# A hybrid inference layer on one core: three-matmul projection steps between the scores, ScalarE's queue reordered, gates loaded sooner, the last norm's work divided anew

### Which function is being tuned?

```python
def ffn_step(h, g, b, wg, wu, wd):
    return layer_norm(ALPHA * h + 0.5 * swiglu(h, wg, wu, wd), g, b)
...
    att..., rec..., (bg, ga, gb) = split(h @ w_in)          # the projection, 5448 columns
...
    logits = jnp.einsum('bqhd,bsd->bqhs', qi, ki).astype(jnp.float32) * (IDX_DIM ** -0.5)
    score = jnp.einsum('bqhs,bqh->bqs', jax.nn.relu(logits), wi.astype(jnp.float32))
...
    logf = jnp.log(lbh + (1.0 - lbh) * jax.nn.sigmoid(fx))
    kk = (1.0 - lbh) * jax.nn.sigmoid(-fx)
...
    mixed = (jax.nn.sigmoid(ga) * (oa @ wa) + jax.nn.sigmoid(gb) * (ob @ wb)) @ wo
    return layer_norm(ALPHA * h + mixed, ln_g, ln_b)
...
        hp = ffn_step(hp, ln1_g[l], ln1_b[l], ffn1_wg[l], ffn1_wu[l], ffn1_wd[l])
        (q, k, v, qi, ki, wi), rec, gates = mixer_inputs(hp, w_in[l], lb_all[l])
        oa = attend_prompt(q, qi, wi, k, v, ki)
        orec, Sp = recur_prompt(*rec)
        hp = mixer_output(hp, oa, orec, gates, g_norm[l], w_a_proj[l], w_b_proj[l], w_out[l], ln2_g[l], ln2_b[l])
        hp = ffn_step(hp, ln3_g[l], ln3_b[l], ffn2_wg[l], ffn2_wu[l], ffn2_wd[l])
```

### Which lines change?

Six things are done in different stages. Projection chunks between scores are cut into steps of three matmuls. The first chunks of the tail come after two quarters of eight, not after all eight; the sigmoids and logarithms of the decay are spread over four projection tiles. In both networks' beginnings ScalarE's heads, Silus and splits stand in another order, and VectorE and TensorE wait for halves of a piece. The gates' loads in the mixer output stand ahead of weight loads. In the last norm six tiles instead of four are turned inside the last loop; ScalarE takes the moments of tiles 1 and 3 (by sums of Copy and Square), GpSimd adds tile 0's beta, VectorE multiplies tile 7 by gamma.

```diff
                               self.plain_operand(self.x_hi, piece, half).bitcast(F32), ALU.subtract).then_inc(self.plain_lo, 1)
     def plain(self, pe, u, x):
 
         piece, j = divmod(x, 2)
-        if u == 0 and j == 0:
-            pe.wait_ge(self.plain_lo, 2 * piece + 2)
-        if piece == 0:
-            pe.wait_ge(self.wlo_done, 4 * u + 2 * j + 2)
         if x >= 4:
             pe.wait_ge((self.silu_done, self.prod_done)[u], x - 3)
         out = self.ps[4 * u + x % 4][:, 0:PW]
         for half in range(2):
             idx = 4 * u + 2 * j + half
+            if u == 0 and j == 0:
+                pe.wait_ge(self.plain_lo, 2 * piece + half + 1)
+            if piece == 0:
+                pe.wait_ge(self.wlo_done, idx + 1)
             hi, lo = self.operand(self.w_hi, idx), self.operand(self.w_lo, idx)
             x_hi, x_lo = self.plain_operand(self.x_hi, piece, half), self.plain_operand(self.x_lo, piece, half)
...
             for k in range(4):
     def _(act):
         for t in range(3):
             ld.copy_low(act, t)
+        act.wait_ge(ld.y_done[0], 3)
+        f.plain_heads(act, 0, [0])
         f.plain_split(act, 0)
+        act.wait_ge(ld.y_done[1], 3)
+        f.plain_heads(act, 0, [1])
         f.plain_split(act, 1)
-        ld.copied(act, 3)
-        f.plain_heads(act, 0)
         f.plain_split(act, 2)
         f.plain_split(act, 3)
...
             if n == 2:
                 f.plain_split(act, 4)
                 f.plain_split(act, 5)
-        for s in range(2):
-            for k in range(3):
-                f.x_head(act, s, k)
+        f.x_head(act, 0, 0)
         f.plain_silu(act, 6)
         f.plain_split(act, 6)
         f.plain_split(act, 7)
+        f.x_head(act, 0, 1)
         f.plain_silu(act, 7)
+        f.x_head(act, 0, 2)
+        for k in range(3):
+            f.x_head(act, 1, k)
...
+    BY_ACT = [1, 3]
+    BY_DVE = [0, 2, 4, 5, 6, 7, 8]
+    BY_POOL = 1
+    SCALED = [0, 1, 2, 3, 4, 5, 6, 8]
...
+        if t < self.BY_POOL:
+            pool.wait_ge(self.scaled, t + 1)
+            pool.tensor_tensor(row[0:n, :], row[0:n, :], self.bet[0:n, :], ALU.add).then_inc(self.pool_shifted, 1)
+
+    def act_mean(self, act, t):
+        i = self.BY_ACT.index(t)
+        act.wait_ge(self.turned, t + 1)
+        if i == 0:
+            act.wait_ge(self.eps_set, 1)
+            act.wait_ge(self.f.mm, self.f.at(self.f.LAST, 1, 6, 1))
+        else:
+            act.wait_ge(self.squares, i)
+        act.activation(self.passed[:], self.psA[t][:], ACT.Copy, accum_out=self.total[:, t:t + 1]).then_inc(self.summed, 1)
+        act.wait_ge(self.summed, i + 1)
+        act.activation(self.minus_mean[:, t:t + 1], self.total[:, t:t + 1], ACT.Copy, scale=-1.0 / D).then_inc(self.mean_done, 1)
+
+    def act_deviation(self, act, t):
+        i = self.BY_ACT.index(t)
+        act.wait_ge(self.mean_done, i + 1)
+        act.activation(self.passed[:], self.psA[t][:], ACT.Square, bias=self.minus_mean[:, t:t + 1],
+                       accum_out=self.squared[:, t:t + 1]).then_inc(self.squares, 1)
+        act.wait_ge(self.squares, i + 1)
+        act.activation(self.sd[:, t:t + 1], self.squared[:, t:t + 1], ACT.Sqrt, bias=self.eps[:],
+                       scale=1.0 / D).then_inc(self.sqrt, 1)
...
     def act_step(self, act, s):
-        if s < self.NT:
+        if s not in self.BY_ACT:
             self.deviation(act, s)
-        if s >= 1:
-            self.normalise(act, s - 1)
+        if s + 1 in self.BY_ACT:
+            self.act_mean(act, s + 1)
+        if s in self.BY_ACT:
+            self.act_deviation(act, s)
+        self.normalise(act, s)
...
+    def scale_by_dve(self, dve, t):
+        n = TT[t][1]
+        dve.wait_ge(self.norm, t + 1)
+        row = self.rows[t % self.ROWS]
+        dve.tensor_tensor(row[0:n, :], row[0:n, :], self.gam[0:n, :], ALU.mult).then_inc(self.dve_scaled, 1)
...
-        if t == 0:
+        if t == self.BY_POOL:
             dve.wait_ge(self.gb_in, 32)
-        dve.wait_ge(self.scaled, t + 1)
+        if t in self.SCALED:
+            dve.wait_ge(self.scaled, self.SCALED.index(t) + 1)
+        else:
+            dve.wait_ge(self.dve_scaled, 1)
...
-    def multiply(self, pe, n, i):
+    def multiply(self, pe, n, i, ks=range(KD)):
 
         t0, w = CHUNKS[i]
         m = self.at[n, i]
-        pe.wait_ge(self.lo_done, n + 1)
-        if m >= self.banks:
-            pe.wait_ge(self.drained, m - self.banks + 1)
-        for k in range(KD):
+        if 0 in ks:
+            pe.wait_ge(self.lo_done, n + 1)
+            if m >= self.banks:
+                pe.wait_ge(self.drained, m - self.banks + 1)
+        for k in ks:
             mm = product3(pe, self.ps[m % self.banks][:, 0:w], self.hi[self.buffer(n)][:, k, :], self.lo[self.buffer(n)][:, k, :],
                           self.c.h_hi[:, k, t0:t0 + w], self.c.h_lo[:, k, t0:t0 + w], k == 0, k == KD - 1)
-        mm.then_inc(self.mm, 1)
+            if k == KD - 1:
+                mm.then_inc(self.mm, 1)
...
     out = []
     for q in range(2 * Decay.NQ):
         out.append(("e", q))
-        if q % 8 == 7:
+        if q % 8 == 1:
             out += chunks[0:3]
             del chunks[0:3]
...
-    def decay(self, act, s_mm, scores):
+    def bound(self, act, s_mm, scores):
 
         act.wait_ge(s_mm, scores)
-        fx, kk = self.fx, self.kk
         act.wait_ge(self.diff_done, 1)
         act.activation(self.lb[:], self.lbp[:, 2, :], ACT.Sigmoid).then_inc(self.sig_done, 1)
-        for h in range(BH):
+        act.wait_ge(self.sig_done, 1)
+        act.activation(self.rest[:], self.lb[:], ACT.Copy, scale=-1.0, bias=1.0).then_inc(self.rest_done, 1)
+
+    def sigmoids(self, act, hs):
+        fx, kk = self.fx, self.kk
+        for h in hs:
             act.activation(kk[:, h, :], fx[:, h, :], ACT.Sigmoid, scale=-1.0).then_inc(self.sig_done, 1)
-        act.wait_ge(self.sig_done, 1 + BH)
-        for h in range(BH):
+            act.wait_ge(self.sig_done, 2 + 2 * h)
             act.activation(fx[:, h, :], fx[:, h, :], ACT.Sigmoid).then_inc(self.sig_done, 1)
...
+    def decay(self, act):
+        fx = self.fx
         act.wait_ge(self.sig_done, 1 + 2 * BH)
-        act.activation(self.rest[:], self.lb[:], ACT.Copy, scale=-1.0, bias=1.0).then_inc(self.rest_done, 1)
...
-    gap = len(units) // EARLY
-    early = {gap * (j + 1) - 1: (NI + 1 + j // 3, j % 3) for j in range(EARLY)}
+    early = [(NI + 1 + j // 3, j % 3) for j in range(EARLY)]
+
+    def steps_behind(n):
+
+        return range(n * EARLY * KD // len(units), (n + 1) * EARLY * KD // len(units))
...
             at, hi, lo = (0, ks_hi, ks_lo) if b == "s" else (DEC + QB * b, k_hi, k_lo)
             product_stacked(pe, ps_s[n % 3][:, 0:w], c.q_stack[:, h, at:at + QB], hi[:, k0:k0 + w],
                             lo[:, k0:k0 + w]).then_inc(s_mm, 1)
-            if n in early:
-                pr.multiply(pe, *early[n])
+            for x in steps_behind(n):
+                pr.multiply(pe, *early[x // KD], [x % KD])
...
-            if n in early:
-                drain(*early[n])
+            if n:
+                for x in steps_behind(n - 1):
+                    if x % KD == KD - 1:
+                        drain(*early[x // KD])
+        drain(*early[EARLY - 1])
         for n in range(NI + 1 + EARLY // 3, FIRST_STEP):
             for i in range(3):
                 drain(n, i)
             if n == NI + 5:
-                dc.decay(act, s_mm, len(units))
+                dc.bound(act, s_mm, len(units))
+                dc.sigmoids(act, range(0, 2))
+            if n == NI + 6:
+                dc.sigmoids(act, range(2, BH))
+            if n == NI + 8:
+                dc.decay(act)
...
+    TURNS = [10, 12, 18, 21, 26, 30]
...
+        def load_pair(t, n):
+            if t >= 2:
+                sp.wait_ge(mul_done, UPS * (t - 2) + 4 * n + 4)
+            for j, g in ((0, 0), (0, 1), (1, 0), (1, 1)):
+                load_sig(t, n, j, g)
+
         load(0)
+        load_pair(0, 0)
         load(1)
-        for t in range(0, KD, 2):
-            for n, (t0, w) in enumerate(PIECES):
-                if t >= 2:
-                    sp.wait_ge(mul_done, UPS * (t - 2) + 4 * n + 4)
-                for j, g in ((0, 0), (0, 1), (1, 0), (1, 1)):
-                    load_sig(t, n, j, g)
-                if t == 0:
-                    if n == 0:
-                        load(2)
-                    sp.dma_start(c.y[:, :, t0:t0 + w], c.y_spill[:, :, t0:t0 + w]).then_inc(y_in[n], 16)
-            if t == 0:
-                norm.load(sp, dram)
-            for n in range(2 * t + 3, min(2 * t + 7, len(WEIGHTS))):
-                load(n)
+        for n, (t0, w) in enumerate(PIECES):
+            if n:
+                load_pair(0, n)
+            if n == 1:
+                load(2)
+            sp.dma_start(c.y[:, :, t0:t0 + w], c.y_spill[:, :, t0:t0 + w]).then_inc(y_in[n], 16)
+        norm.load(sp, dram)
+        for t in range(2, KD, 2):
```

(64 more changed lines are left out.)

### What did one profiled run look like?

One profiled execution on the slowest core, in us unless ns is written; L12 is line 12 of the kernel. 1 busy time (PEld: TensorE's weight loads), 2 busy tenths in 40 slices (PEclk: granted clock), 3 DMA queues, 4 the chain that ended last, 5 costly groups with the idle time before them and its releaser, 6 DMA issues. The chain is left out here.

```text
span 2665.8 us, 51584 instructions
## 1 busy us (share of the span) xinstructions
PE 2546.8 (96%) x18852; PEld 2486.7 (93%) x18852; DVE 1540.0 (58%) x3482; ACT 973.0 (36%) x1947; POOL 747.9 (28%) x526
## 2 busy tenths in 40 slices
PE   7999999999999999999989988999999999999996
PEld 7999999999989799999987877999899999999996
DVE  5444444444464689999636574555754444444447
ACT  4333333333353552222524574212633333333332
POOL 2433333333311112122211220312143333333333
PEclk8999999999999999999999899999999999999998
DMA  3111111111222012222230000622011111111112
GB/s 114 46 51 47 47 47 47 47 47 47 66 66 57 21 32 57 94 93 90 89 99 1 9 1 9 194 67 81 1 49 48 47 47 47 48 53 56 47 48 81
DMA packets 150364, 149.35 MB, mean 56 GB/s; under 512 B 20784, under 2 KB 137104, under 8 KB 150240
## 3 DMA queue, kind: packets, MB, share of 16 engines
q1 hardware_dynamic: 146784, 134.48, 16.5%
q10 hardware_dynamic: 3456, 13.17, 1.2%
HBM read 123.82 MB, written 23.79 MB: 55 GB/s over the span
## 5 line engine op out<-in xcount | busy, mean ns | idle before, releaser
L611 PE MATMUL ffn_ps<-ffn_xh,ffn_wh 128*128 128x268 f32 x2240 | 640.0, 286 | 0.0
L612 PE MATMUL ffn_ps<-ffn_xl,ffn_wh 128*128 128x268 f32 x2240 | 639.8, 286 | 0.0
L613 PE MATMUL ffn_ps<-ffn_xh,ffn_wl 128*128 128x268 f32 x2240 | 639.8, 286 | 0.0
L459 POOL TENSOR_TENSOR ffn_wl<-ffn_raw,ffn_wh 128x512 fp32r<-128x512 f32 x240 | 304.2, 1288 | 510.4 <-ACT ffn_wh L455 510.4
L611 PEld LDWEIGHTS ffn_ps<-ffn_xh,ffn_wh 128*128 128x128 f32 x2240 | 422.0, 188 | 0.0
L612 PEld LDWEIGHTS ffn_ps<-ffn_xl,ffn_wh 128*128 128x128 f32 x2240 | 421.4, 188 | 0.0
L613 PEld LDWEIGHTS ffn_ps<-ffn_xh,ffn_wl 128*128 128x128 f32 x2240 | 421.2, 188 | 0.0
L72 PE MATMUL ffn_ps<-ffn_hid_hi,ffn_wh 128*128 128x268 f32 x1408 | 404.5, 287 | 0.4 <-DVE y L727 0.4
L73 PE MATMUL ffn_ps<-ffn_hid_lo,ffn_wh 128*128 128x268 f32 x1408 | 403.6, 287 | 0.0
L74 PE MATMUL ffn_ps<-ffn_hid_hi,ffn_wl 128*128 128x268 f32 x1408 | 401.7, 285 | 0.0
L72 PE MATMUL ixp_ps<-h_hi,ixp_hi 128*128 128x384 f32 (+1 forms) x1032 | 339.0, 328 | 10.1 <-POOL ixp_lo L1211 3.9
(11 more groups left out here) (339 smaller groups left out, 4590.9 us busy)
## 6 DMA issues: line engine op xcount, KB each, us to landing
ffn_raw<-in_ffn_wu SPq DMA_DIRECT2D x22, 1024.0 KB, 5.4
ffn_raw_dn<-in_ffn_wd SPq DMA_DIRECT2D x22, 1024.0 KB, 4.9
ffn_raw<-in_ffn_wg SPq DMA_DIRECT2D x20, 1024.0 KB, 5.3
ixp_raw<-in_w_in SPq DMA_DIRECT2D x39, 512.0 KB, 3.8
spill<-y ACTq DMA_DIRECT2D x24, 536.0 KB, 2.7
mo_sig<-spill SPq DMA_DIRECT2D x64, 134.0 KB, 3.2
y_spill<-y SPq DMA_DIRECT2D x4, 1072.0 KB, 5.5
y<-y_spill SPq DMA_DIRECT2D x4, 1072.0 KB, 8.8
```

Of the source, the lines that this page charges most:

```text
L459: pool.tensor_tensor(self.operand(self.w_lo, idx, idx >= 14), self.source(idx), self.operand(self.w_hi, idx, idx >= 14).bitcast(F32), ALU. ...
L611: pe.matmul(out, hi[:, k, :], x_hi[:, k, :], start=k == 0 and o in (0, 1, 2), stop=False, skip_group_check=True)
L612: pe.matmul(out, hi[:, k, :], x_lo[:, k, :], start=False, stop=False, skip_group_check=True)
L613: mm = pe.matmul(out, lo[:, k, :], x_hi[:, k, :], start=False, stop=k == 3, skip_group_check=True)
```

### How fast was the old version?

| what | value |
|---|---|
| time of the profiled execution | 2667.49 us |
| its span | 2665.8 us |
| TensorE matmul busy (PE) | 2546.8 us, 96% |
| VectorE busy (DVE) | 1540.0 us, 58% |
| ScalarE busy (ACT) | 973.0 us, 36% |
| GpSimd busy (POOL) | 747.9 us, 28% |
| mean granted TensorE clock | 0.977 |

### What did the forecast say?

TensorE was taken to bound the kernel, busy for 2546.8 of 2665.8 us. Savings of 4 + 5 + 5.5 + 2 + 6 = 22.5 us, plus 1 us for the clock, gave 2644 us, range 2633 to 2656 us.

### Faster or slower?

The kernel now needs 1.4% less time.

The changed kernel took 2632.04 us (median of four runs, 2628.15 to 2633.59 us) against 2668.15 us (median of four runs of the kernel before); the ratio is 0.9857, 95% interval 0.9832 to 0.9882. The profiled execution took 2632.66 us with a span of 2631.0 us; TensorE was busy for 2531.8 us of it (96%), and its mean granted clock was 0.979.

A forecast was written before the change was run, and what follows sets the result against it.

The forecast's parts named there:

- the last norm: Kernel's end, from VectorE's moments to its last beta addition: 25.7 us falls to 18.5, counted as 6 us saved.
- the score term: Between the scores: TensorE waits 6.5 us for ScalarE's relu; steps of three matmuls give back about 5.
- fewer falls of the granted clock: Added to the summed savings: 1 us because TensorE's clock drops less often behind waits.
- The networks' beginnings: First-half operands late by 7.2 and 2.6 us; heads ahead of weight splits give back about 4 of 9.8 us.
- the way to the other side: TensorE stalls at turns 4 and 5 for ScalarE, score steps starve VectorE: about 2674 us; chance of slower 0.03.
- the drains' waits: TensorE's waits for ScalarE, 3.4 us behind the sigmoids and 2.8 ahead of the tail, go nearly whole: about 5.5 us.
- the gates: Mixer output: of TensorE's 4.1 us of waits for the mixer's sums, earlier gates save about 2.

### Why was the prediction wrong?

I predicted 2644 us, 2633 to 2656 us, as a sum of terms of which the largest, 6 us, was the last norm.

**The main cause.** Cutting the projection between the scores into steps of three matmuls, in place of whole chunks of 24 in one burst, took 18 of the 36 us. With whole chunks put back alone in the changed kernel, the stretch from the first to the last score matmul took 91.85 us in place of 73.66 and the time rose from 2632.04 to 2649.25 us; with the steps alone in the kernel before, it took 75.14 us in place of 91.44. The other gains are read from stretches of the traces; no run took them away one by one.

**The step that failed first: the size of the score term.** I took TensorE's wait for ScalarE's relu, 6.5 us in all, as the whole loss of the stage, and put down 5; it was 18. The reading behind it, that TensorE bounds the kernel wherever it isn't seen to wait, did not hold in this stretch: with whole chunks VectorE and TensorE fill it in turn. A unit is one score product. VectorE adds it to the score in 0.55 us (61.0 us for 111 units seen), TensorE multiplies it in 0.32 us, so between bursts VectorE sets the pace, and TensorE waits for a free buffer; in each burst of 3.9 us TensorE has the projection to do, and VectorE is idle for 2.7 to 4.0 us. Units 61.0, nine idle stretches 30.5 and gaps 1.9 make VectorE's 93.5 us (rounded). With steps it is 62.8 and 11.2: both work at once, TensorE is busy for 71.55 of the 73.66 us at a granted clock of 1.00, and now its own work does fill the stage. Bursts of 12 matmuls left 21.1 us of gaps and a stage of 80.37 us. With half of the columns of VectorE's sums left out and whole chunks the units fell to 48.0 us, but the idle stretches grew to 36.7 us, and the stage still took 85.84 us.

TensorE's row didn't show this for two reasons. Pipelined matmuls that follow each other slowly count as busy: PE was busy for 84.65 of 91.44 us, though the score matmuls alone were held up for 20 us (214 intervals between two of them took 54.6 us; at about 0.16 us each, their spacing in the changed kernel, they take 34). And the weight loads' own row, which I had read and left out, had another 14.8 us of waits for the same relu.

The waits of all engines from 870 to 962 us of the kernel before (total us, times, longest us) show the same hold-up on two engines more:

```profile
DVE score L1902 <- ACT ix_scratch L1832: 26.5, 8, 3.9
PEld ix_ps L1160 <- ACT ix_scratch L1832: 14.8, 34, 2.0
```

With VectorE at work or held up throughout, its 26.5 us were the row to take; the changed kernel keeps 6.3 us of that wait, and 20.2 less is near the 17.8 us that the stage gained.

**The clock was priced too low.** I added 1 us for fewer falls of the granted clock. In the beginning of the first network the mean granted clock rose from 0.93 to 0.96, in the projection behind the scores from 0.99 to 1.00. In that last stretch 9.4 us were saved, 6.2 of them waits (3.4 behind the sigmoids, 2.8 ahead of the tail's first chunks), and the other 3.2 fit a clock of 0.99 over 410 us (an estimate: 1% of 410 us is 4). I had put down 5.5 us there; with whole chunks back between the scores the stretch kept its 400.17 us, so these are gains of the spread sigmoids and the earlier tail. In the score stage the clock rose as well, from 0.94 to 1.00, but that is not what made the 18 us: with whole chunks it took 91.44 us at 0.94 and 91.85 at 0.96, and with bursts of 12 matmuls it took 80.37 us at 1.00.

Around 905 us of the kernel before, behind a wait of 1.75 us, the score matmuls of 328 columns begin 0.27 us apart in place of 0.15, at the lower of the clock's two levels (1.2 in place of 2.4 GHz; the granted clock is 0.50 from 904 to 906 us). The Trainium skill, "TensorE: Matmul & The Clock Gate", section "HAM oscillation — how this bites in real kernels", says that waits which recur between groups of matmuls send the array to its lower clock again and again; the trace agrees in part, since the clock fell at three places of this stage, and not behind each of its nine bursts.

**The networks' beginnings.** Predicted 4 us for both; the first alone gave 9.2 (102.42 to 93.20 us). The wait of 7.2 us for the first half of the network's operand went whole, where I had kept more than half of it for loads and the split. TensorE's idle time in the stretch fell by 7.1 us (17.1 to 10.1), its busy time by 2.2 us at the higher clock. A wait of 4.2 us for GpSimd's rest of a weight stays: it now stands ahead of the first product, which so begins only 2.7 us sooner (14.27 in place of 16.98 us). Two kernels with the old order took 102.42 and 103.44 us, the changed kernel 93.20.

**A term I had not priced.** Between the first network's steady products and the first score 4.7 us went. There the weight split for the fifth projection tile had been late by 3.9 us (TensorE for GpSimd's rest); the change moves its head ahead in ScalarE's queue. I had read over that part of the change.

**The last norm had the wrong sign.** I expected 6 us from fewer moments and additions on VectorE behind the last product; it cost 4 to 5 us. The last loop took 35.83 us in place of 28.84, the rest 28.92 in place of 30.89; with the old last norm put back alone they took 28.84 and 31.65 again, and the kernel 2622.74 us. Of the 7.0 us in the loop 3.6 are more busy time of TensorE, the two turns moved there (1.03 us or more each) and a lower clock among it, and 3.4 idle time. From VectorE's first moments behind the loop to the end of its last addition (2604.18 to 2627.06 us) it took 22.9 us, where I had estimated 18.5.

I had named a stall of TensorE only as the way to the other side, at the turns of tiles 4 and 5 and for ScalarE's two extra passes. A stall came, but at the turn of tile 3, and for VectorE and GpSimd. The timelines show the stall, which I read as its chief cause; no run took it away alone. ScalarE, VectorE and GpSimd around it (start, duration, instruction, idle time ahead):

```profile
2583.45 0.29 ACT L1101 ACTIVATE ln_sd<-ln_sq,ln_eps 128x1 f32<-128x1 f32 x1
2587.32 1.20 ACT L1120 ACTIVATE ln_low<-ln_psA,ln_nb,ln_rs 128x1024 f32<-128x1024 f32 x1 [3.58 <-DVE ln_nb L1146]
```

```profile
2585.05 0.43 DVE L731 TENSOR_TENSOR y<-y,ffn_ps 128x268 f32<-128x268 f32 x1 [0.30 <-PE ffn_ps L74]
2585.40 0.15 DVE L1143 RECIPROCAL ln_rs<-ln_sd 128x1 f32<-128x1 f32 x1
2585.59 1.70 DVE L1146 SCALAR_TENSOR_TENSOR ln_nb<-ln_mm,ln_rs 128x1 f32<-128x1 f32 x1
```

```profile
2584.92 2.35 POOL L1081 TENSOR_TENSOR ln_low<-ln_low,ln_beta 128x1024 f32<-128x1024 f32 x1
```

Tile 1's deviation is ready at 2583.74 us, but its factors stand in VectorE's queue behind a sum that ends at 2585.48. Then one factor of a single column takes 1.70 us in place of 0.16, and ends when GpSimd's addition of tile 0's beta, which the change put there, ends (2587.27). ScalarE stands idle for 3.58 us before it normalises tile 1, and TensorE, in order, waits 2.9 us at the turn that needs its PSUM bank; the granted clock then falls for part of the loop (mean 0.95). The held-up factor makes about 1.5 of the 2.9 us (an estimate: 1.70 less 0.16).

I had added up VectorE's instructions by their durations when nothing else ran, and not asked which of them GpSimd's work would meet. The kernel before already showed such a meeting, in VectorE's last factors and a multiplication on GpSimd that ends with them (2657.02 us):

```profile
2654.71 2.32 DVE L1104 SCALAR_TENSOR_TENSOR ln_nb<-ln_mv,ln_rs 48x1 f32<-48x1 f32 x1
```

```profile
2654.68 2.34 POOL L1064 TENSOR_TENSOR ln_high<-ln_high,ln_gamma 128x1024 f32<-128x1024 f32 x1 [1.33 <-ACT ln_high L1082]
```

New with the change is that whole additions meet it too: two of them took 3.11 and 2.61 us, where all nine before took 1.22 or 1.23.

**What was right.** The direction; that the drains' waits go whole (none is left); the gates and the second network's beginning, 2.7 us together from the mixer output's first product to the network's first steady one, close to the 2 us for the gates and a share of the 4 us for the beginnings (the waits for the mixer's sums fell from 4.1 to 1.1 us and that for the operand from 2.6 to 0.4 us, but new waits of 2.8 and 2.3 us came in their place). That the total missed by only 12 us is luck: the score term was 13 us too small and the last norm's 10 us or more too large, so that these two nearly cancel.

### What carries over to other kernels?

Ask of each stretch which engine's work, laid end to end with its idle time, fills it: an engine that is busy for 58% of the span can bound a stage, and a pipelined TensorE that is "busy" may be paced by it. Work that fills in between should come in pieces no longer than what the buffers hold for the slowest consumer, and when elementwise work is moved to GpSimd, look first at what VectorE has in its queue at that moment.

### What did the runs show of the hardware?

VectorE and GpSimd held each other up for whole instructions. An addition of two 128x1024 operands takes VectorE 1.22 us; begun at 2599.77 us, 0.35 us behind a GpSimd multiplication (2599.42 to 2601.80), it took 3.11. It goes the other way too: the last multiplication on GpSimd took 5.43 us in place of 2.33 in the kernel before, while VectorE's one multiplication and two additions ran until 2623.6.

```profile
2620.13 1.21 DVE L1153 TENSOR_TENSOR ln_high<-ln_high,ln_gamma 128x1024 f32<-128x1024 f32 x1
2621.26 2.35 DVE L1164 TENSOR_TENSOR ln_high<-ln_high,ln_beta 128x1024 f32<-128x1024 f32 x2
```

```profile
2620.38 5.43 POOL L1078 TENSOR_TENSOR ln_low<-ln_low,ln_gamma 48x1024 f32<-48x1024 f32 x1 [3.47 <-ACT ln_low L1120]
```

The Trainium skill, "GPSIMD Engine Reference", section "1. Specifications", says that GpSimd's SBUF interfaces are shared with VectorE, with contention where a VectorE instruction has two SBUF inputs; these rows agree, and add that here the one that came second waited for the end of what the other had begun.

Halving the columns of VectorE's sums from 392 to 196 took them from 622 to 423 ns only. The stretch of attention and recurrence, whose instructions were the same in all eight kernels, took 282.37 to 300.68 us in their profiled executions, at granted clocks of 0.93 to 0.87: a difference of totals below some ten us says little here, and the stretches say more.
